# Who makes the weight remainders of the first up stage: GpSimd's 11 given to VectorE

## The chip, the cores and the metric

The kernel runs on the 8 cores of one Trainium2 chip. Each core computes a window of the tokens by itself, with no exchange between cores. The time is that of the device from start to end, which the slowest core sets, in microseconds. Lower is better.

## The reference

A decoder trunk of two layers over 1024 tokens of width 1024. Layer 0 mixes tokens by retention, layer 1 by sliding-window attention with sinks; each is followed by a gated feed-forward part with a causal convolution of width 3. Every part stands between modulated norms. What matters here is the feed-forward part, whose up projection is 1024 to 2 x 2816 and whose down projection is 2816 to 1024:

```
def conv_ffn(h, w_up, conv_w, conv_b, w_down):
    S = h.shape[1]
    u = h @ w_up
    u_pad = jnp.pad(u, ((0, 0), (CONV_WIDTH - 1, 0), (0, 0)))
    uc = conv_b + sum(conv_w[j] * u_pad[:, j:j + S] for j in range(CONV_WIDTH))
    gate, val = jnp.split(uc, 2, axis=-1)
    return (jax.nn.silu(gate) * val) @ w_down
```

The modulation vectors are products of silu(c) with matrices of the same size as the weights, of which 14 vectors of 1024 are made.

## The kernel before

**Split products.** All data is float32. A product is made of rounded parts: the weight tile is split into a high part (rounded to the fp32r type) and a remainder (the tile less its high part), and so are the activations. TensorE then makes three matmuls for each 128x128 block: high by high, high by remainder, remainder by high (`three`, L427 to L429). In layer 1 two do, over a moving operand of both parts (`two`, L433 and L434).

**The stream.** A core reads all weights once, as 224 tiles (n = 0 to 223) of 128x1024 float32, 512 KB each, each holding 8 blocks. Between them, at places given by `UNITS_BEFORE`, come 112 units: 128x1024 pieces of the modulation matrices, which VectorE multiplies with the row c and sums (L1232, one column of a modulation vector each). SyncE issues all these transfers in one fixed order into raw buffers, seven of them from the first up stage on; before it refills one it waits until the piece in it was used (`used`). Of each weight tile, ScalarE makes the high part (L882, `feed` of the scalar block) into one of NW = 3 buffers `w_split`, once TensorE has finished the tile three before. Then the remainder is made by VectorE (L1249) or, for tiles in the set `ON_POOL`, by GpSimd (L1810). `USED` records which engine's semaphore counts the piece, and TensorE (`w_ready`) and SyncE wait on that one.

**The stages**, by first tile: queries, gates and keys from 0, tokens from 32, values from 40 (N_V), retention output from 56 (N_OUT), the first up stage from 72 (N_UP0, 44 tiles), the first down stage from 116 (N_DOWN0, 22 tiles), shared keys and values from 138 (N_KV), queries from 142, attention output from 150, the second up stage from 158, the second down stage from 202. `ON_POOL` takes every tile with n % 4 == 3 from 40 to 137 and from 202 on: 30 tiles, of which 11 (75, 79, ..., 115) are in the first up stage and 5 in the first down stage.

**The first up stage.** Tile 72 + 2f holds gate columns, tile 73 + 2f value columns, f from 0 to 21. TensorE makes each tile's 24 matmuls of 260 columns into one of four PSUM banks; the first two tiles are interleaved block by block, since they wait for the layer's input (`first_pieces`). The order of work on each engine is written out by hand:

- ScalarE (`up_window`), for each tile: the high part of the tile two further on; then, when TensorE is done with this tile, the convolution's last tap with its bias out of PSUM (L1097); after a gate tile the high part of the gated product of f - 1 (L1107), after a value tile the silu of the gate (L1103).
- VectorE (`ffn`), for each tile: `feed(n_up + i + 2)`, which is the remainder of the tile two further on unless that is in `ON_POOL`, with the unit due ahead of it (one in four tiles, ahead of tiles 73, 77, ...); then the two other taps of this tile (`taps`, L1675 and L1676), which wait for ScalarE's L1097 and free the bank.
- GpSimd (`ffn`), for each f: its remainder, if there is one up to tile 75 + 2f; the product of gate and value (L1836), when both are ready; its remainder for the next matmuls (L1838), after ScalarE's L1107.

So one group of four tiles has four remainders, eight taps, one unit, two gate-times-value products. The layer's input ahead of the stage ends with GpSimd's L1828. In the first down stage there is one unit ahead of each of tiles 117 to 128.

Of the kernel before, what the change touches and what calls it, by code (L numbers as in the profile page):

```python
# [68 lines left out]
N_V = N_XT + KT  # L69
N_OUT = N_V + 4 * RH  # L70
N_UP0 = N_OUT + 2 * KT
N_DOWN0 = N_UP0 + 2 * FT
N_KV = N_DOWN0 + FT
# [3 lines left out]
N_DOWN1 = N_UP1 + 2 * FT  # L77
N_W = N_DOWN1 + FT
# [32 lines left out]
STREAM, PLACE = _stream_order()  # L111
NW = 3

ON_POOL = {n for n in range(N_V, N_W) if n % 4 == 3 and not N_KV <= n < N_DOWN1}

PLACES = [(PLACE[N_UP0], 7), (PLACE[N_XT + 2], 5), (0, 3)]

# [17 lines left out]
def _used():  # L135

    made, count = [], {"unit": 0, "vector": 0, "pool": 0}
    for kind, n in STREAM:
        who = "unit" if kind == "unit" else "pool" if n in ON_POOL else "vector"
        count[who] += 1  # L140
# [38 lines left out]
def trunk(nc, x_d, xt_d, c_d, cols_d, stream_d, sinks_d, rel_d, hot_d, tab_d, ktab_d, qtab_d, pos_d, kmask_d, out):  # L179
# [5 lines left out]
    with ctx:  # L185
# [1028 lines left out]
        def _(v):  # L1214
# [12 lines left out]
            def units(count):  # L1227

                for u in range(united[0], min(united[0] + count, len(VECTORS) * KT)):
                    i = STREAM.index(("unit", u))  # L1230
                    r = landed(v, i)
                    v.scalar_tensor_tensor(r, r, 1.0, c_row, ALU.mult, ALU.mult,  # L1232
                                           accum_out=mods[:, u:u + 1]).then_inc(unit_used, 1)
                    united[0] += 1
                    if u % KT == KT - 1:
                        used(v, i)
                        m = slice(u + 1 - KT, u + 1)
                        link(v.tensor_tensor(mods[:, m], mods[:, m], cols[:, C_ADAB + u + 1 - KT:C_ADAB + u + 1],
                                             ALU.add))

            def feed(n):

                while fed[0] <= min(n, N_W - 1):
                    m = fed[0]
                    if not N_XT <= m < N_V:
                        units(sum(UNITS_BEFORE.get(i, 0) for i in range(m + 1)) - united[0])
                    if m not in ON_POOL:
                        v.wait_ge(w_hi, m + 1)
# [536 lines left out]
        def _(gp):  # L1785
# [18 lines left out]
            def feed(n):  # L1804

                while fed[0] <= min(n, N_W - 1):
                    m = fed[0]
                    if m in ON_POOL:
                        gp.wait_ge(w_hi, m + 1)
# [185 lines left out]
```

## Time and profile before

| | us |
|---|---|
| median of 3 runs (lowest, highest) | 1007.87 (1007.82, 1008.9) |
| the profiled execution, device time | 1011.49 |
| its span on the slowest core, core 0 | 1009.7 |
| spans of cores 1 to 7 | 1005.3, 1002.2, 997.0, 995.5, 1003.0, 992.8, 1006.1 |
| busy on core 0: TensorE matmuls | 879.1 (87%) |
| VectorE | 728.8 (72%) |
| ScalarE | 445.8 (44%) |
| GpSimd | 201.2 (20%) |
| DMA, mean | 191 GB/s |

The profile is one execution, shown for its slowest core; busy time is the time in which an engine had an instruction at work. In the trace, PE is TensorE's matmuls, PEld its weight loads, DVE is VectorE, ACT is ScalarE, POOL is GpSimd, SP is SyncE, and L1249 is line 1249 of the kernel. An instruction that is blocked after it started is shown as a longer one. Matmuls overlap, so their single durations don't add up to time; the distance of their starts does.

### The profile page before, as it was taken

How to read it: one execution, taken by the hardware profiler on the slowest of the kernel's cores; microseconds unless marked ns; L12 is line 12 of the kernel's file. 1: busy time of each engine (PE TensorE's matmuls, PEld its weight loads, DVE VectorE, ACT ScalarE, POOL GpSimd, SP SyncE). 2: the span in 40 equal slices, each digit the busy share in tenths (PEclk: the TensorE clock that was granted, in tenths of full speed). 3: DMA queues.
4: the chain of work that ended last, by engine and by line, in shares of the span. 5: the costliest groups of instructions: out<-in, count | busy, mean ns of one | idle time of the engine just before them, and what ended most of it. 6: DMA issues, size and time to landing. Idle time of an engine off the chain costs nothing.

```text
span 1009.7 us, 16044 instructions; the slowest of 8 cores (992.8 to 1009.7 us)
## 1 busy us (share of the span) xinstructions
PE 879.1 (87%) x6338; PEld 812.5 (80%) x6338; DVE 728.8 (72%) x1159; ACT 445.8 (44%) x815; POOL 201.2 (20%) x144
## 2 busy tenths in 40 slices
PE   2189889999999989988879999999888787999896
PEld 1068788887899989988869999989776365999885
DVE  3655465877758788976778887786688537899755
ACT  1144451222312223333526666635365434899652
POOL 0000000000000002211147767612000000355422
PEclk9589999999999999998989999999898567999899
DMA  8786764454278889868707676788334014687760
GB/s 237 240 261 176 195 194 111 130 166 125 85 206 268 258 274 287 269 195 263 230 21 224 229 231 236 228 270 295 105 125 138 9 44 124 197 260 264 238 210 23
DMA packets 58914, 192.86 MB, mean 191 GB/s; under 512 B 6101, under 2 KB 13655, under 8 KB 58583
## 3 DMA queue, kind: packets, MB, share of 16 engines
q1 hardware_dynamic: 48384, 176.18, 55.4%
q10 hardware_dynamic: 10455, 15.65, 6.0%
q8 instruction: 50, 0.82, 0.4%
q14 instruction: 25, 0.20, 0.1%
HBM read 188.08 MB, written 3.73 MB: 190 GB/s over the span
## 4 chain that ended last, share of the span: by engine, by line
PE 34%; DVE 31%; DMA 17%; issue 8%; ACT 7%; POOL 3%; ACTq 0%; DVEq 0%; POOLq 0%
DMA raw<-in_stream 15%; DVE w_split L1249 10%; PE ps L427 8%; PE ps L428 8%; PE ps L429 8%; DVE raw L1232 5%; ACT w_split L882 4%; PE ps L842 2%; DMA x_keys<-in_x 2%; PE ps L785 1%; DVE conv L1675 1%; PE ps L666 1%; PE ps L433 1%; DVE squares L1525 1%; POOL w_split L1810 1%
## 5 line engine op out<-in xcount | busy, mean ns | idle before, releaser
L1249 DVE TENSOR_TENSOR w_split<-raw,w_split 128x1024 fp32r<-128x1024 f32 x194 | 249.1, 1288 | 98.2 <-ACT w_split L882 96.9
L882 ACT ACTIVATE w_split<-raw 128x1024 fp32r<-128x1024 f32 x224 | 234.4, 1052 | 141.1 <-DMA raw<-in_stream 86.1
L427 PE MATMUL ps<-tokens,w_split 128*128 128x260 f32 (+1 forms) x448 | 145.8, 326 | 35.0 <-DVE w_split L1249 29.8
L1232 DVE SCALAR_TENSOR_TENSOR raw<-raw,c_row 128x1024 f32<-128x1024 f32 x112 | 142.7, 1284 | 40.6 <-DMA raw<-in_stream 40.3
L1810 POOL TENSOR_TENSOR w_split<-raw,w_split 128x1024 fp32r<-128x1024 f32 x30 | 73.6, 2453 | 420.1 <-ACT w_split L882 420.0
L429 PE MATMUL ps<-tokens,w_split 128*128 128x260 f32 (+1 forms) x448 | 143.0, 319 | 0.0
L428 PE MATMUL ps<-tokens,w_split 128*128 128x260 f32 (+1 forms) x448 | 142.5, 318 | 0.0
L427 PEld LDWEIGHTS ps<-tokens,w_split 128*128 128x128 f32 x448 | 86.3, 193 | 44.4 <-DVE w_split L1249 32.8
L427 PE MATMUL ps<-h_layer,w_split 128*128 128x260 f32 x384 | 109.6, 285 | 9.6 <-POOL h_layer L1828 4.9
L428 PE MATMUL ps<-h_layer,w_split 128*128 128x260 f32 x384 | 108.5, 283 | 0.0
L429 PE MATMUL ps<-h_layer,w_split 128*128 128x260 f32 x384 | 108.5, 283 | 0.0
L428 PEld LDWEIGHTS ps<-tokens,w_split 128*128 128x128 f32 x448 | 86.6, 193 | 5.9
L429 PEld LDWEIGHTS ps<-tokens,w_split 128*128 128x128 f32 x448 | 86.4, 193 | 5.3
L433 PE MATMUL ps<-h_layer,w_split 128*128 128x260 f32 x352 | 88.5, 292 | 2.2 <-DVE h_layer L1610 1.3
L434 PE MATMUL ps<-h_layer,w_split 128*128 128x260 f32 x352 | 86.9, 284 | 0.0
L427 PEld LDWEIGHTS ps<-h_layer,w_split 128*128 128x128 f32 x384 | 72.3, 188 | 12.5 <-issue 4.5
L427 PE MATMUL ps<-scores,w_split 128*128 128x260 f32 (+1 forms) x256 | 73.5, 287 | 6.3 <-DVE w_split L1249 6.3
L1836 POOL TENSOR_TENSOR conv<-conv 128x260 f32<-128x260 f32 (+1 forms) x44 | 62.8, 1427 | 54.0 <-DVE conv L1676 54.0
L428 PE MATMUL ps<-scores,w_split 128*128 128x260 f32 (+1 forms) x256 | 72.8, 284 | 0.0
L429 PE MATMUL ps<-scores,w_split 128*128 128x260 f32 (+1 forms) x256 | 72.7, 284 | 0.0
L429 PEld LDWEIGHTS ps<-h_layer,w_split 128*128 128x128 f32 x384 | 72.3, 188 | 0.0
L428 PEld LDWEIGHTS ps<-h_layer,w_split 128*128 128x128 f32 x384 | 72.2, 188 | 0.0
(210 smaller groups left out, 2025.4 us busy)
## 6 DMA issues: line engine op xcount, KB each, us to landing
raw<-in_stream SPq DMA_DIRECT2D x328, 512.0 KB, 5.1
raw<-in_xt SPq DMA_DIRECT2D x8, 512.0 KB, 5.5
x_keys<-in_x ACTq DMA_DIRECT2D x2, 1528.0 KB, 12.0
gs_dram<-spare ACTq DMA_DIRECT2D x16, 130.0 KB, 3.8
silu_g<-gs_dram ACTq DMA_DIRECT2D x1, 2080.0 KB, 11.2
x_keys<-in_x ACTq DMA_DIRECT2D x1, 1040.0 KB, 15.4
qtab<-in_qtab ACTq DMA_DIRECT2D x1, 1040.0 KB, 9.8
bias_dram<-bias_row ACTq DMA_DIRECT2D x1, 1040.0 KB, 13.1
```

Source lines behind the costliest of these rows:

```text
L427: pe.matmul(o, wh, xh, start=first, stop=False)
L428: pe.matmul(o, wh, xl, start=False, stop=False)
L429: return pe.matmul(o, wl, xh, start=False, stop=last)
L433: pe.matmul(o, wh, x, start=first, stop=False)
L434: return pe.matmul(o, wl, x, start=False, stop=last)
L666: pe.matmul(bank(5)[:, 0:3 * P], ident, tab[:, 0:3 * P], start=True, stop=True)
L842: last = pe.matmul(bank(4 + b)[HD * half:HD * half + HD, 0:W], vtok[0:rows, j, b, P * t + HD * half:P * t + HD * half + HD], pT[0:rows, g ...
L882: act.activation(w_r[:, m % NW, 0, :], landed(act, PLACE[m]), ACT.Copy).then_inc(w_hi, 1)
L1232: v.scalar_tensor_tensor(r, r, 1.0, c_row, ALU.mult, ALU.mult, accum_out=mods[:, u:u + 1]).then_inc(unit_used, 1)
L1249: v.tensor_tensor(w_r[:, m % NW, 1, :], landed(v, PLACE[m]), w_r[:, m % NW, 0, :].bitcast(F32), ALU.subtract).then_inc(raw_used, 1)
L1810: gp.tensor_tensor(w_r[:, m % NW, 1, :], landed(gp, PLACE[m]), w_r[:, m % NW, 0, :].bitcast(F32), ALU.subtract).then_inc(raw_used_pool, 1)
L1836: gp.tensor_tensor(m, m, conv[:, f % 2, 0, 0:n_tok], ALU.mult).then_inc(f_mul, 1)
```

## The change

The set of tiles whose remainder GpSimd makes loses those of the first up stage. VectorE's `feed` makes these 11 remainders instead, each at the tile's turn in its order, so all 44 of the stage are its own. The counts in `USED` follow by themselves. 19 tiles stay on GpSimd: 8 before the stage, 5 in the first down stage, 6 in the second.

```diff
--- before
+++ after
@@ -111,7 +111,7 @@
 STREAM, PLACE = _stream_order()
 NW = 3
 
-ON_POOL = {n for n in range(N_V, N_W) if n % 4 == 3 and not N_KV <= n < N_DOWN1}
+ON_POOL = {n for n in range(N_V, N_W) if n % 4 == 3 and not (N_UP0 <= n < N_DOWN0 or N_KV <= n < N_DOWN1)}
 
 PLACES = [(PLACE[N_UP0], 7), (PLACE[N_XT + 2], 5), (0, 3)]
```

## Rows read from the trace of the kernel before

**Rows 1.** The page of the slowest core: its span and the chain that ended last.
```profile
span 1009.7 us, 16044 instructions; the slowest of 8 cores (992.8 to 1009.7 us)
...
PE 34%; DVE 31%; DMA 17%; issue 8%; ACT 7%; POOL 3%; ACTq 0%; DVEq 0%; POOLq 0%
```
**Rows 2.** Busy us (and instructions) by engine in stretches; last: clock, DMA share, GB/s.
```profile
528.00:540.00 12.00, 11.18 (x93) 10.97 (x92) 9.72 (x14) 7.96 (x15) 8.59 (x6) 1.00 0.62 207
540.00:648.00 108.00, 108.00 (x900) 108.00 (x900) 87.01 (x124) 70.27 (x112) 76.61 (x48) 1.00 0.70 226
648.00:708.00 60.00, 56.22 (x460) 55.18 (x460) 43.88 (x54) 27.63 (x41) 15.93 (x8) 1.00 0.87 275
```
**Rows 3.** The chain that ended last, from 540 to 648 us alone.
```profile
by line: PE ps L428 32.8%; PE ps L429 32.7%; PE ps L427 32.6%; DVE raw L1232 1.1%; ACT conv L1097 0.5%; DVE conv L1675 0.5%; issue 0.4%; DVE conv L1676 0.0%
```
**Rows 4.** Timeline, TensorE: start us, us, then [idle before <- what ended it]; cores 0, 6.
```profile
530.10 0.39 PE L427 MATMUL ps<-h_layer,w_split 128*128 128x260 f32 x1 [0.82 <-POOL w_split L1810]
...
518.72 0.39 PE L427 MATMUL ps<-h_layer,w_split 128*128 128x260 f32 x1 [0.86 <-POOL w_split L1810]
```
**Rows 5.** Groups by line, 516 to 648 us; VectorE's remainders as min/median/max ns.
```profile
L1249 DVE TENSOR_TENSOR w_split<-raw,w_split x32: 1215/1564/1792, 523.0 to 644.8; 128x1024 fp32r<-128x1024 f32 x32
...
L1836 POOL TENSOR_TENSOR conv<-conv 128x260 f32<-128x260 f32 x21 | 35.0, 1667 | 21.7 <-DVE conv L1676 21.7
L1810 POOL TENSOR_TENSOR w_split<-raw,w_split 128x1024 fp32r<-128x1024 f32 x11 | 26.5, 2413 | 4.3 <-ACT w_split L882 4.3
```
**Rows 6.** Timeline at the stage's entry: VectorE, then ScalarE, then GpSimd.
```profile
527.20 0.48 DVE L1676 SCALAR_TENSOR_TENSOR conv<-ps,cols,conv 128x258 f32<-128x258 f32 x1
...
529.34 1.79 DVE L1249 TENSOR_TENSOR w_split<-raw,w_split 128x1024 fp32r<-128x1024 f32 x1 [0.25 <-ACT w_split L882]
...
533.18 1.69 DVE L1249 TENSOR_TENSOR w_split<-raw,w_split 128x1024 fp32r<-128x1024 f32 x1
...
526.54 1.05 ACT L882 ACTIVATE w_split<-raw 128x1024 fp32r<-128x1024 f32 x1
...
536.17 0.57 ACT L1097 ACTIVATE conv<-ps,cols 128x260 f32<-128x260 f32 x1 [1.06 <-PE ps L429]
...
527.67 2.38 POOL L1810 TENSOR_TENSOR w_split<-raw,w_split 128x1024 fp32r<-128x1024 f32 x1 [2.32 <-ACT w_split L882]
```
**Rows 7.** Timeline of one group of four tiles: VectorE, ScalarE, GpSimd.
```profile
591.54 1.23 DVE L1249 TENSOR_TENSOR w_split<-raw,w_split 128x1024 fp32r<-128x1024 f32 x1
...
597.39 0.49 DVE L1675 SCALAR_TENSOR_TENSOR conv<-ps,cols,conv 128x259 f32<-128x259 f32 x1 [1.65 <-ACT conv L1097]
...
598.64 1.75 DVE L1249 TENSOR_TENSOR w_split<-raw,w_split 128x1024 fp32r<-128x1024 f32 x1 [0.25 <-ACT w_split L882]
...
593.90 0.57 ACT L1097 ACTIVATE conv<-ps,cols 128x260 f32<-128x260 f32 x1 [1.05 <-PE ps L429]
...
595.78 1.04 ACT L882 ACTIVATE w_split<-raw 128x1024 fp32r<-128x1024 f32 x1
...
599.67 0.57 ACT L1097 ACTIVATE conv<-ps,cols 128x260 f32<-128x260 f32 x1 [1.06 <-PE ps L429]
...
596.90 2.41 POOL L1810 TENSOR_TENSOR w_split<-raw,w_split 128x1024 fp32r<-128x1024 f32 x1 [0.20 <-ACT w_split L882]
```
**Rows 8.** Waits from 648 to 700 us (total, times, longest), then timeline, VectorE and GpSimd.
```profile
PE ps L427 <- POOL w_split L1810: 1.9, 2, 1.3
...
ACT w_split L882 <- DMA raw<-in_stream: 15.9, 7, 3.5
...
655.62 3.42 DVE L1232 SCALAR_TENSOR_TENSOR raw<-raw,c_row 128x1024 f32<-128x1024 f32 x1
...
655.46 2.49 POOL L1810 TENSOR_TENSOR w_split<-raw,w_split 128x1024 fp32r<-128x1024 f32 x1 [1.18 <-ACT w_split L882]
```

## The prediction, on record before the result

> **What bounds the kernel now.** I read the page first: the slowest core spans 1009.7 us and its chain that ended last is mixed, TensorE 34%, VectorE 31%, DMA 17% [rows 1]. A mixed chain says that each stage has a limit of its own, so I went to the busy time by stretch. In the first up stage, from 540 to 648 us, TensorE is busy 108.00 of 108.00 us at a granted clock of 1.00, beside 87 us of VectorE, 77 of GpSimd and 70 of ScalarE [rows 2]. The chain confined to that stretch agrees: 98% of it is the three matmul lines [rows 3]. TensorE never sits idle there, on any remainder, whoever makes it. Only the entry has a gap: from 528 to 540 TensorE is busy 11.18 of 12.00 us [rows 2], and the one idle time that makes this is the first matmul of the fourth tile at 530.10 us, held 0.82 us by GpSimd's remainder. It is 0.86 us on core 6, the fastest [rows 4], and between these two on the other six. After the stage, from 648 to 708, TensorE loses 3.8 us [rows 2].
>
> The pace of TensorE: ScalarE's L1097 takes a finished tile out of PSUM, and where it waits for TensorE its start marks a tile's end. Its starts at 593.90 and 599.67 are two tiles apart [rows 7]: 5.77 us, 2.885 us a tile, 11.54 us for a group of four tiles with one ON_POOL tile.
>
> **The change part by part.** It takes 11 remainders (tiles 75, 79, ... 115) from GpSimd and puts them on VectorE. Nothing is added elsewhere; the engines' queues keep their order, and the two waits on the tile (TensorE's before its matmuls, SyncE's before it refills the raw buffer) now look at VectorE's count.
>
> Removed from GpSimd: 11 of 2413 ns, 26.5 us [rows 5]. Added to VectorE: 11 of its own L1249. These ran between 1215 and 1792 ns, median 1564 [rows 5]. I take 1.22 us each, 13.4 us in all, since the long ones are those that met GpSimd: the one at 598.64 lasts 1.75 us and lies over GpSimd's remainder of 596.90 to 599.31 [rows 7]; the one at 529.34 lasts 1.79 us over that of 527.67 to 530.05 [rows 6]. The ends are 1.22 and 1.79 us, 13.4 and 19.7 us in all. VectorE also gets back about 0.55 us a group, since that long one has nothing to meet any more. So VectorE's work rises from 87.0 in 108 us, which is 9.3 in a group of 11.54, to 9.9 or 10.5, or 11.1 at the blocked price: under TensorE's 11.54 in each case.
>
> Load alone doesn't settle it; the order does. In each group VectorE stands idle 1.65 us ahead of the taps at 597.39 [rows 7], waiting for ScalarE's L1097. In the queue the new remainder comes just before these taps. Its high part is copied by ScalarE from 595.78 to 596.83 [rows 7], so the remainder would run from about 597.0 to 598.2. The taps (two instructions, 0.49 us each, 0.93 us together) start at 598.2 instead of 597.4 and end at 599.1 instead of 598.4. The next remainder, which at present runs 598.64 to 600.39, then runs 599.1 to 600.3. By 600.3 VectorE stands where it stood before, and the displacement of 0.8 us does not reach the next group. TensorE wants the added tile at the end of the tile before it, about 599.55; it is there at 598.2 instead of 599.31. Margin grows from 0.2 to 1.3 us, so the steady part is worth nothing in either direction: TensorE's 108 us of matmuls hide it. If that cover were gone, the price would be up to 13.4 us.
>
> At the entry ScalarE's high copy of the fourth tile ends at 527.59, and VectorE's second tap ends at 527.68, so VectorE is free [rows 6]. The remainder runs to 528.9 instead of 530.05, and TensorE is done with the third tile at 530.10 - 0.82 = 529.28 [rows 4]. So **all 0.82 us goes**, and 0.4 us is to spare. What is late next? The second tile after, 77, whose remainder now ends at 534.87 [rows 6] (GpSimd's second product blocks it). The tile ahead of it ends just before the L1097 of 536.17, at about 536.0 [rows 6], and with the gain at 535.2. A margin of 0.3 us is left where there was 1.1, and the remainder itself moves little: GpSimd's gate-times-value product in front of it must now wait for the remainder of tile 76, which ends about 531.0 instead of 531.13. I count this as no stall; bound from below, if VectorE came 0.3 to 0.5 us later than I have it, 0.2 us of the gain would be lost.
>
> The down stage. Here TensorE waits 1.9 us for GpSimd's remainders, and ScalarE waits 15.9 us for transfers [rows 8]. The tiles of this stage on GpSimd stay there. The large block at its start, VectorE's column product that lasts 3.42 us over GpSimd's 2.49 us remainder [rows 8], concerns tile 119, which isn't touched. Transfers start when a raw buffer comes free, and all of these releases are set by TensorE's pace, 0.82 us earlier on all cores alike. The raw buffer of each added tile comes free another 1.1 us sooner, but the DMA engines are only 0.70 busy through the stage [rows 2], so that buffer's next transfer just lands earlier and waits. I take 0; the ends are +0.8 (the saturated stretch gives the gain back) and -2.5 (all the idle time of 648 to 708 but the 1.3 us at its first wait goes).
>
> Sum: 0.82 gained at entry + 0 in the steady part + 0 behind = 0.8 us. The profiled execution took 1011.49 us around its span of 1009.7, so 1010.7 for it; the median of the runs shown is 1007.87, 0.36% below that execution, and 0.8 us is the same on it: **1007.0 us**.
>
> A rule from the Trainium skill on those collisions, SBUF — State Buffer, section "SBUF: two separate sides": VectorE (with two SBUF inputs) and GpSimd take a common port pair as an exclusive lock for a whole instruction, and whoever started first blocks the other. The trace agrees in its sizes: 1.79, 1.75 and 3.42 us where an unblocked one has 1.22. The rule speaks for the change (11 holds of 2.4 us go) and against it (11 holds of 1.2 us come, in front of GpSimd's products). By it alone the sum is what it is above; its bad half is the first rival.
>
> **The rivals.**
> Slower: *the added remainder holds up GpSimd's products, and these hold up ScalarE.* The chain is: taps, GpSimd's product, ScalarE's copy L1107, and behind it in ScalarE's queue the high copy of a tile that TensorE wants. For it: the products already average 1667 ns [rows 5], of which most is blocked time, as GpSimd needs 2413 ns for four times the columns, so about 0.6 us for one. Also the remainder after a column product ends at 591.54 + 1.23 = 592.8, one us before TensorE wants it (593.9 less a little) [rows 7]. Against it: in my order nothing is displaced beyond 600.3. It decides from a displacement of 1.0 us in the steady part (0.3 us at entry). Should each of the remaining 10 groups lose between 0.1 us (1.14 of added work less the 1.0) and 0.9 (another 0.8 of blocked product), that is 1 to 9 us; middle 5, less the 0.8 gained: **1012.1 us**.
>
> Faster by more: *earlier free buffers relieve the saturated transfers of the down stage.* For it: TensorE's losses there start from transfers. Against it: DMA is 0.70 busy before, so there is no queue to shorten. It would give up to 2.5 more: **1004.6 us**.
>
> No gain: *the down stage's transfers don't move with the stage* and swallow the 0.8 us: **1007.9 us**. For it: DMA is busy 0.87 between 648 and 708 [rows 2]. Against it: the releases that start these transfers move with TensorE.
>
> **How the numbers follow.** Forecast 0.65, no gain 0.17, slower 0.09, faster by more 0.09. Under 0.2%, that is 2.0 us, a difference of this kernel can't be told from none. The forecast and the no-gain case both lie within it (0.82), and I take 0.02 off for the forecast's outer edge on the fast side: same 0.80, faster 0.11, slower 0.09. The likeliest case's own range is 1006.2 to 1007.9. The range for 8 in 10 takes in the no-gain case with the 1.1 us by which the runs of before differ, and nearly all of the faster case, which runs from 1004.6 up: 1004.9 to 1009.0.
>
> **What would show it.** Right: TensorE still busy 108 of 108 us in the same stretch of the up stage and no wait of its fourth tile; 44 remainders on L1249 there with a median near 1.22; in each group VectorE idle about 1.3 us ahead of the added remainder and hardly ahead of the taps, which start 0.8 us later in the group; GpSimd's products no longer than before. Wrong: any wait of TensorE for L1249 between 530 and 648, above all at tile 77 or on the tile after a column product (the slower rival), or down-stage waits whose sum moved by more than 1 us (the other two).

## The result, and the profile after

| | us |
|---|---|
| before, median of 20 runs (lowest, highest) | 1009.78 (1007.26, 1057.17) |
| after, median of 20 runs (lowest, highest) | 1006.52 (1002.72, 1055.17) |
| ratio after / before, 95% interval | 0.9969 (0.9957 to 0.998) |

The change is worth 3.1 us by this ratio, between 2.0 and 4.3. The highest times are those of slow runs (in the kernel after, with cores at a mean granted clock of 0.81 to 0.91 where the other runs have 0.92 to 0.94), and the ratio leaves them out. The forecast was 0.8 us, 1007.0 us, with 0.80 of the chance on "not to be told from none" and 0.11 on faster. The direction is right and the median of 1006.52 lies in the range of 1004.9 to 1009.0, but the size is not right, and that the time came so near is in part luck: the forecast started from 1007.87, the median of three runs, where that of 20 is 1009.78. From its own start, 3.1 us less would be 1004.7, just outside the range. What follows separates the part of the 3.1 us that the traces account for from the part that they don't.

The page of the kernel after, of its slowest core, now core 5: the span (1009.7 before [rows 1]) and the chain that ended last. Spans of cores 0 to 7: 1003.9, 999.6, 1002.6, 999.0, 997.0, 1005.3, 996.1, 1002.8.

```profile
span 1005.3 us, 16044 instructions; the slowest of 8 cores (996.1 to 1005.3 us)
...
PE 53%; DVE 22%; DMA 9%; issue 7%; ACT 5%; POOL 2%; ACTq 1%; DVEq 0%; POOLq 0%
```

The chain has gone from 34% to 53% TensorE, but before one reads that as a gain of the change: this chain runs on another core, and in the stages ahead of the change it takes another path. The stages themselves are the surer view. Here are their lengths on each core, from the start of a stage's first matmul to that of the next stage's first (for the two down stages to the start of their own last matmul on L427 or L433), as the mean over the eight cores and the range.

| | first matmul of the up stage, mean (latest core) | first up stage | first down stage | from there to the second up stage | second up stage | second down stage |
|---|---|---|---|---|---|---|
| before | 510.3 (516.8) | 131.75 (131.7 to 131.8) | 66.9 (65.1 to 68.3) | 137.3 | 91.3 | 52.0 |
| after | 511.5 (514.2) | 130.69 (130.6 to 130.7) | 66.5 (64.6 to 68.2) | 137.3 | 91.1 | 52.0 |

The first up stage is shorter on every core, by 1.06 us, where the cores of one kernel differ by 0.1 us. The only other stage that clearly moved is the second up stage, by 0.2 us. The down stage scatters by 3 us between the cores of one run, and the start of the up stage by 11 us between them before and 5.5 after, although the kernels are the same up to there.

Inside the up stage, core 0, busy us in two stretches (columns as in [rows 2]), then the chain that ended last and TensorE's waits in the stage:

```profile
528.00:540.00 12.00, 12.00 (x102) 12.00 (x101) 10.69 (x17) 7.58 (x13) 6.04 (x5) 1.00 0.78 255
...
540.00:640.00 100.00, 100.00 (x834) 100.00 (x833) 86.53 (x124) 65.97 (x107) 43.24 (x35) 1.00 0.74 231
```

```profile
by line: PE ps L428 33.5%; PE ps L429 33.3%; PE ps L427 33.2%
```

```profile
PE ps L427 <- POOL h_layer L1828: 4.9, 4, 2.5
```

From 528 to 540, TensorE is now busy 12.00 of 12.00 us (11.18 in [rows 2]), and the only waits of the stage are those for its input, as before. The chain is 100% TensorE. VectorE is busy 86.5 us in 100. From 540 to 640 of the kernel before it is busy 81.3, so an added remainder costs it 0.6 us a group net, not 1.22.

VectorE's remainders in the stage (min/median/max ns), and GpSimd's gate-times-value products:

```profile
L1249 DVE TENSOR_TENSOR w_split<-raw,w_split x44: 1212/1217/1767, 520.1 to 644.9; 128x1024 fp32r<-128x1024 f32 x44
...
L1836 POOL TENSOR_TENSOR conv<-conv 128x260 f32<-128x260 f32 x21 | 33.6, 1598 | 57.7 <-DVE conv L1676 57.7
```

The 44 remainders have a median of 1217 ns, where those of the kernel before (33, of which the trace has 32) had 1564 [rows 5]; five still last 1.7 us or more, over one of GpSimd's small operations. The Trainium skill, SBUF — State Buffer, section "SBUF: two separate sides", says that VectorE with two SBUF inputs and GpSimd lock each other out for whole instructions. The trace agrees: with GpSimd's 2.4 us operations gone, the long remainders that lay over them are gone too. GpSimd's products changed little, 1598 ns from 1667.

The entry, VectorE's timeline on core 0 (the stage begins 2.9 us earlier here than in the trace before). The second tap, the added remainder of tile 75, the remainder of 76, and that of 77:

```profile
524.27 0.49 DVE L1676 SCALAR_TENSOR_TENSOR conv<-ps,cols,conv 128x258 f32<-128x258 f32 x1
524.70 1.22 DVE L1249 TENSOR_TENSOR w_split<-raw,w_split 128x1024 fp32r<-128x1024 f32 x1
...
526.77 1.22 DVE L1249 TENSOR_TENSOR w_split<-raw,w_split 128x1024 fp32r<-128x1024 f32 x1
...
530.03 1.70 DVE L1249 TENSOR_TENSOR w_split<-raw,w_split 128x1024 fp32r<-128x1024 f32 x1
```

Tile 75's remainder starts 0.43 us after the second tap and ends at 525.92. Tile 77's ends at 531.73 and TensorE doesn't wait for it.

One group of the steady part, VectorE, then ScalarE: the added remainder at 581.03, the taps behind it, the next remainder, the next taps; ScalarE's high copy of the added tile between its L1097.

```profile
581.03 1.23 DVE L1249 TENSOR_TENSOR w_split<-raw,w_split 128x1024 fp32r<-128x1024 f32 x1 [1.08 <-ACT w_split L882]
582.18 0.48 DVE L1675 SCALAR_TENSOR_TENSOR conv<-ps,cols,conv 128x259 f32<-128x259 f32 x1
...
583.10 1.22 DVE L1249 TENSOR_TENSOR w_split<-raw,w_split 128x1024 fp32r<-128x1024 f32 x1
584.72 0.49 DVE L1675 SCALAR_TENSOR_TENSOR conv<-ps,cols,conv 128x259 f32<-128x259 f32 x1 [0.41 <-ACT conv L1097]
...
578.35 0.57 ACT L1097 ACTIVATE conv<-ps,cols 128x260 f32<-128x260 f32 x1 [1.06 <-PE ps L429]
...
579.96 1.04 ACT L882 ACTIVATE w_split<-raw 128x1024 fp32r<-128x1024 f32 x1
581.23 0.57 ACT L1097 ACTIVATE conv<-ps,cols 128x260 f32<-128x260 f32 x1 [0.23 <-PE ps L429]
...
584.12 0.57 ACT L1097 ACTIVATE conv<-ps,cols 128x260 f32<-128x260 f32 x1 [1.06 <-PE ps L429]
```

In the kernel before, the L1097 that the taps at 597.39 [rows 7] wait for is this one:

```profile
596.79 0.57 ACT L1097 ACTIVATE conv<-ps,cols 128x260 f32<-128x260 f32 x1
```

The added remainder fills the idle time, VectorE has 1.08 us left ahead of it, and by the next taps it waits for ScalarE again (0.41 us at 584.72). The displacement has died out there, within the group, as forecast. It was 0.35 us (the taps at 582.18 start 0.95 us after their L1097 does, where those at 597.39 started 0.60 us after theirs), not 0.8. Part of this is that ScalarE made the high copy sooner, 1.61 us after the L1097 at 578.35, where it was 1.88 us after the one at 593.90 [rows 7].

### The profile page after: what moved, and what is told of

Read it like the earlier page. It is cut to its first block, busy times and chain, and to the rows that moved or that the text cites. A ratio compares the mean times of both kernels' runs of the same rounds, so it can differ in the third digit from the quotient of the medians.

```text
span 1005.3 us, 16044 instructions; the slowest of 8 cores (996.1 to 1005.3 us)
## 1 busy us (share of the span) xinstructions
PE 881.3 (88%) x6338; PEld 817.0 (81%) x6338; DVE 735.3 (73%) x1170; ACT 446.4 (44%) x815; POOL 166.7 (17%) x133
## 4 chain that ended last, share of the span: by engine, by line
PE 53%; DVE 22%; DMA 9%; issue 7%; ACT 5%; POOL 2%; ACTq 1%; DVEq 0%; POOLq 0%
PE ps L427 14%; PE ps L429 14%; PE ps L428 14%; DVE w_split L1249 9%; DMA raw<-in_stream 8%; ACT w_split L882 3%; DMA pos<-in_pos 2%; DVE raw L1232 2%; PE ps L842 2%; PE ps L433 1%; PE ps L785 1%; PE ps L434 1%; PE ps L666 1%; DVE conv L1675 1%; DVE squares L1525 1%
## 5 line engine op out<-in xcount | busy, mean ns | idle before, releaser
L1249 DVE TENSOR_TENSOR w_split<-raw,w_split 128x1024 fp32r<-128x1024 f32 x205 | 256.3, 1254 | 99.5 <-ACT w_split L882 96.8
L427 PE MATMUL ps<-tokens,w_split 128*128 128x260 f32 (+1 forms) x448 | 148.3, 331 | 31.2 <-DVE w_split L1249 26.8
L1232 DVE SCALAR_TENSOR_TENSOR raw<-raw,c_row 128x1024 f32<-128x1024 f32 x112 | 146.8, 1320 | 34.2 <-DMA raw<-in_stream 33.8
L429 PE MATMUL ps<-tokens,w_split 128*128 128x260 f32 (+1 forms) x448 | 145.4, 325 | 0.0
L428 PE MATMUL ps<-tokens,w_split 128*128 128x260 f32 (+1 forms) x448 | 145.1, 324 | 0.0
L427 PEld LDWEIGHTS ps<-tokens,w_split 128*128 128x128 f32 x448 | 88.9, 198 | 39.3 <-DVE w_split L1249 28.5
L427 PE MATMUL ps<-h_layer,w_split 128*128 128x260 f32 x384 | 109.4, 285 | 8.7 <-POOL h_layer L1828 4.9
L1810 POOL TENSOR_TENSOR w_split<-raw,w_split 128x1024 fp32r<-128x1024 f32 x19 | 46.7, 2456 | 407.4 <-ACT w_split L882 407.3
L428 PEld LDWEIGHTS ps<-tokens,w_split 128*128 128x128 f32 x448 | 89.3, 199 | 5.9
L429 PEld LDWEIGHTS ps<-tokens,w_split 128*128 128x128 f32 x448 | 89.1, 199 | 5.3
L433 PE MATMUL ps<-h_layer,w_split 128*128 128x260 f32 x352 | 88.6, 293 | 1.9 <-DVE h_layer L1610 1.0
L427 PEld LDWEIGHTS ps<-h_layer,w_split 128*128 128x128 f32 x384 | 72.3, 188 | 11.4 <-issue 4.4
L427 PE MATMUL ps<-scores,w_split 128*128 128x260 f32 (+1 forms) x256 | 73.1, 286 | 2.3 <-DVE w_split L1249 2.3
```

The costliest lines, as they stand in the source:

```text
L427: pe.matmul(o, wh, xh, start=first, stop=False)
L428: pe.matmul(o, wh, xl, start=False, stop=False)
L429: return pe.matmul(o, wl, xh, start=False, stop=last)
L433: pe.matmul(o, wh, x, start=first, stop=False)
L1249: v.tensor_tensor(w_r[:, m % NW, 1, :], landed(v, PLACE[m]), w_r[:, m % NW, 0, :].bitcast(F32), ALU.subtract).then_inc(raw_used, 1)
L1810: gp.tensor_tensor(w_r[:, m % NW, 1, :], landed(gp, PLACE[m]), w_r[:, m % NW, 0, :].bitcast(F32), ALU.subtract).then_inc(raw_used_pool, 1)
```

## The experiments

Theory A: TensorE is the bound of the stage, the gain is the one wait at the fourth tile, and its cost is the idle time plus what the matmul pipeline needs to start again. Theory B: 2 us more come from the other ten remainders, through VectorE or the down stage. In the first eight kernels below, cores 2 to 7 had a mean granted clock of about 0.82 (cores 2, 3) or 0.88 in the up stage, against 1.00 (2.4 GHz) on cores 0 and 1, and the totals stood at 1029 to 1034 us; so the stage is read on cores 0 and 1 there. (In one of them, that with every second tile doubled, cores 4 to 7 had 0.98 to 1.00.)

**The kernel before, unchanged.**

> The kernel before once more, unchanged, timed as if it were a change: it shows what the comparison calls a difference when there is none. Both theories: ratio 1.000, and 131.7 us on every core from the first matmul of the first up stage to the first of the down stage. If its ratio is as far as 0.2% from 1, the excess of the change over 1 us is within what chips and runs do.

Ratio 1.0008 (0.9983 to 1.0032); up stage 131.7 us on cores 0 and 1. The comparison invents no difference, but with an interval this wide it can't tell 2 us. A comparison of this kind near full clock was not made.

**The first of the eleven alone.**

```
-ON_POOL = {... if n % 4 == 3 and not N_KV <= n < N_DOWN1}
+ON_POOL = {... if n % 4 == 3 and not (n == N_UP0 + 3 or N_KV <= n < N_DOWN1)}
```

> Only tile 75, the first of the 11, goes to VectorE; the other ten stay on GpSimd. Theory A (the gain is the wait at the fourth tile, 0.82 us of idle that with the restart of the matmul pipeline costs 1.08 us): the up stage is 130.7 us on every core as in the kernel after, and the total is 1.1 us lower than before, ratio 0.999. Theory B (part of the 3.1 us comes from the other ten, through VectorE or the down stage): ratio near 1 less a part, at most a third of the 3.1 us here.

Ratio 1.0006 (0.9983 to 1.003); up stage 131.3 us on both cores: 0.4 us gained, neither theory's number. Where the other 0.7 us went, TensorE's timeline and GpSimd's, core 0:

```profile
532.05 0.39 PE L427 MATMUL ps<-h_layer,w_split 128*128 128x260 f32 x1 [0.41 <-POOL w_split L1810]
...
529.60 2.40 POOL L1810 TENSOR_TENSOR w_split<-raw,w_split 128x1024 fp32r<-128x1024 f32 x1 [0.20 <-ACT w_split L882]
```

The wait at tile 75 is gone and there is a new one, for GpSimd's remainder of tile 79, 0.41 us. This is what stood next in line. In the kernel before, GpSimd's remainder of tile 79 ends 0.33 us before TensorE's first matmul on it:

```profile
539.01 2.40 POOL L1810 TENSOR_TENSOR w_split<-raw,w_split 128x1024 fp32r<-128x1024 f32 x1 [0.21 <-ACT w_split L882]
...
541.74 0.28 PE L427 MATMUL ps<-h_layer,w_split 128*128 128x260 f32 x1
```

So a TensorE that comes 1.08 us earlier, while GpSimd's remainder comes only 0.2 us earlier (counted from the stage's start), finds it late. The starts of the matmuls around this wait are 0.68 and 0.23 us apart instead of 0.12 each, which is 0.67 us for a wait shown as 0.41. At tile 75 of the kernel before, they are 1.10 and 0.22: 1.08 us for a wait shown as 0.82. And 1.08 less 0.67 is the 0.4 us gained.

**The other ten without the first.**

```
-ON_POOL = {... if n % 4 == 3 and not N_KV <= n < N_DOWN1}
+ON_POOL = {... if n % 4 == 3 and not (N_UP0 + 3 < n < N_DOWN0 or N_KV <= n < N_DOWN1)}
```

> The ten tiles 79 to 115 go to VectorE, tile 75 stays on GpSimd. Theory A: the wait of 0.82 us stays, the up stage keeps its 131.7 us, ratio 1.000. Theory B: the up stage keeps 131.7 us too, but the down stage is shorter by 1 to 2 us on the slowest core, ratio 0.998.

Ratio 1.0004 (0.9982 to 1.0026). Up stage 131.7 and 131.8 us. TensorE's one wait for GpSimd's remainder in it, core 0:

```profile
PE ps L427 <- POOL w_split L1810: 0.8, 1, 0.8
```

The ten alone give nothing in the up stage. They are worth 0.67 us there only once the first has moved.

**The first two.**

```
-ON_POOL = {... if n % 4 == 3 and not N_KV <= n < N_DOWN1}
+ON_POOL = {... if n % 4 == 3 and not (N_UP0 <= n < N_UP0 + 8 or N_KV <= n < N_DOWN1)}
```

> Tiles 75 and 79 go to VectorE, the nine from 83 on stay on GpSimd. With tile 75 alone, TensorE met GpSimd's remainder of tile 79 0.41 us late and lost 0.67 of its 1.08 us again. Theory A1 (tile 79 is a one-time hazard: the work before it still runs behind the entry's burst): up stage 130.7 us on cores at full clock, no wait for L1810. Theory A2 (each GpSimd remainder has 0.2 us of margin against the old pace, so the next one takes the wait over): a wait of 0.4 us at tile 83, up stage 131.3 us.

Up stage 130.9 us, between the two: the next GpSimd remainder, tile 83, holds TensorE by steps of 0.29 and 0.23 us between matmul starts instead of 0.12 each, 0.28 us. So the hazard dies away along the stage, 1.08, 0.67, 0.28, and each of the first two tiles moved took one term away. The third term must go with tile 83 or a later one, since the whole change gives 1.06 us; which, wasn't tried.

**The added remainders made twice.** How much cover is left?

```
                     if m not in ON_POOL:
                         v.wait_ge(w_hi, m + 1)
+                        if N_UP0 + 3 < m < N_DOWN0 and m % 4 == 3:
+                            mark(v.tensor_tensor(bank(6, 2), landed(v, PLACE[m]),
+                                                 w_r[:, m % NW, 0, :].bitcast(F32), ALU.subtract))
```

> The changed kernel, in which VectorE makes each of the ten remainders 79 to 115 twice (once more into two idle PSUM banks, ahead of the real one): 1.2 us more VectorE work in each group of four tiles, 11.2 of 11.54 us in all. Theory A (only the load counts, as long as it is under TensorE's 11.54 us): up stage still 130.7 us. Rival (order counts: a displacement over 1.0 us ahead of the taps reaches the tile after a column product): TensorE waits for L1249 in most groups, stage longer by 1 to 9 us.

Up stage 137.9 and 137.8 us, 7.2 us more, though VectorE's load fits: the rival on the order holds. TensorE's waits for L1249 (L1252 here) in the stage on core 0, then the ring of work on VectorE, ScalarE and GpSimd, and the matmuls that wait for it:

```profile
PE ps L427 <- DVE w_split L1252: 4.2, 10, 0.4
```

```profile
561.17 1.23 DVE L1250 TENSOR_TENSOR ps<-raw,w_split 128x1024 f32<-128x1024 f32 x1 [1.13 <-ACT w_split L882]
...
569.76 0.48 DVE L1679 SCALAR_TENSOR_TENSOR conv<-ps,cols,conv 128x258 f32<-128x258 f32 x1
570.16 1.21 DVE L1252 TENSOR_TENSOR w_split<-raw,w_split 128x1024 fp32r<-128x1024 f32 x1
...
573.42 1.23 DVE L1250 TENSOR_TENSOR ps<-raw,w_split 128x1024 f32<-128x1024 f32 x1 [1.13 <-ACT w_split L882]
574.56 1.22 DVE L1252 TENSOR_TENSOR w_split<-raw,w_split 128x1024 fp32r<-128x1024 f32 x1
...
570.38 1.60 POOL L1839 TENSOR_TENSOR conv<-conv 128x260 f32<-128x260 f32 x1 [2.14 <-DVE conv L1679]
...
572.02 0.42 ACT L1107 ACTIVATE gated_ffn<-conv 128x260 fp32r<-128x260 f32 x1 [1.79 <-POOL conv L1839]
572.35 1.04 ACT L882 ACTIVATE w_split<-raw 128x1024 fp32r<-128x1024 f32 x1
...
563.58 0.39 PE L427 MATMUL ps<-h_layer,w_split 128*128 128x260 f32 x1 [0.45 <-DVE w_split L1252]
...
575.84 0.39 PE L427 MATMUL ps<-h_layer,w_split 128*128 128x260 f32 x1 [0.45 <-DVE w_split L1252]
```

Ten waits, one in each group, 0.6 us lost at the first and 0.7 at the others. It isn't the tile behind the column product that is late, as the prediction's rival had it (but for once, at 594.09, and by 0.2 us), but the doubled tile itself, ready at 575.78. Its start hangs on a ring: the remainders and taps that VectorE does without a pause from 561.17 to 570.25, GpSimd's product at 570.38 (blocked by VectorE's remainder of 570.16, so 1.60 us long), ScalarE's L1107 and high copy, and again VectorE, at 573.42. The group takes 12.26 us (waits at 563.58 and 575.84), 0.72 more than TensorE's 11.54. Of the 1.14 us added (two starts on VectorE, 573.42 and 574.56) 0.72 came out, so the ring of the changed kernel had 0.42 us to spare, an estimate that takes the rest of the ring as unchanged. On cores 4 to 7, whose tiles take longer at the lower clock, the same kernel's up stage is 138.0 to 138.8 us against 138.0 to 139.9 in two runs of the changed kernel at such clocks (a_all and d_all below): covered.

**Twice at every second tile.**

The same edit with `m % 2 == 1`.

> The same with every second remainder from 77 on made twice: 2.4 us more per group, 12.4 us against TensorE's 11.54. Both theories: VectorE becomes the bound and the stage grows by some 10 groups x 0.9 = 9 us, with waits for L1249; less would say that blocked time in VectorE's rows is not load.

Up stage 149.0 to 149.4 us on all cores, 18.5 us more, twice the 9 us that the load gives. Core 0, busy us in a stretch of the stage (columns as above), and two of its waits, one group apart:

```profile
540.00:640.00 100.00, 90.45 (x720) 87.38 (x720) 90.99 (x123) 54.52 (x90) 41.32 (x30) 1.00 0.64 196
...
560.41 0.39 PE L427 MATMUL ps<-h_layer,w_split 128*128 128x260 f32 x1 [0.90 <-DVE w_split L1252]
...
573.79 0.39 PE L427 MATMUL ps<-h_layer,w_split 128*128 128x260 f32 x1 [0.90 <-DVE w_split L1252]
```

VectorE is at 91.0 of 100 us, so it isn't full when it is the cause; the ring has waits on the other engines in it. This is why the load was the wrong measure of the cover. The ring gives the right one: a group now takes 13.38 us (560.41 to 573.79), one added instruction more than the 12.26 of the kernel before this, and ten groups of two added instructions less the 0.42 us to spare are 10 x (2 x 1.14 - 0.42) = 18.6 us. Measured are 18.5.

**The change itself, four times.**

> The change itself, timed beside its parts on the same chip. Theory A: up stage 130.7 us, total 1.1 us lower, ratio 0.999. Theory B: 3.1 us lower again, ratio 0.997, and the sum of what the first tile and the other ten give.

Ratio 0.9993 (0.9963 to 1.0022), up stage 130.7 and 130.6 us.

> The change again, for the total. Theory A (all of it is the 1.08 us at the fourth tile): 1.1 us lower, ratio 0.999. Theory B (3.1 us, as first timed): ratio 0.997.

Ratio 1.0008 (0.9978 to 1.0038), up stage 130.6 and 130.7 us.

> The change once more, for the total. Theory A (1.08 us on every core): ratio 0.999, up stage 130.7 us. Theory B (3.1 us): ratio 0.997.

With all cores near full clock again (totals near 1007 us): ratio 0.9978 (0.9954 to 1.0001), up stage 130.6 or 130.7 us on all eight cores.

> The change a last time for the total, since 3.1 us and 2.2 us were measured where the traces of all cores show 1.08 us in the up stage and no other stage shorter. Theory A (1.08 us, the rest is how the slowest core's start and the shared transfers fall from run to run): ratio 0.998 to 1.000, mean over the cores' spans 1 us lower. Theory B (a real 2.5 to 3 us): ratio 0.997, mean over the cores 2.5 us lower too.

Ratio 0.998 (0.9962 to 0.9999), up stage the same. The mean over the cores' spans and runs falls by 0.2 us in the third of these (to 999.3) and by 1.0 us in the fourth (1002.1 from 1003.0), each known to about 0.5 us: both fit the 1 us that the traces show for a core, and neither fits 2.5. The slowest core's span falls by 2.0 and 2.2 us (1004.7 from 1006.7 and 1008.3 from 1010.5), known to 0.8 or 0.9. The further 1 to 2 us would be in how far the slowest core stands behind the mean, 5.5 and 6.3 us against 7.2 and 7.5 before, but they are less than twice their error. Whether anything narrows that, and what, these runs don't show.

**The five tiles of the first down stage moved too.**

```
-ON_POOL = {... if n % 4 == 3 and not N_KV <= n < N_DOWN1}
+ON_POOL = {... if n % 4 == 3 and not N_UP0 <= n < N_DOWN1}
```

> The change, and the five tiles of the first down stage (119 to 135) go to VectorE as well; GpSimd makes remainders only before the first up stage and in the last stage. Theory A (what waits for GpSimd there is held by GpSimd's 2.4 us and by the column product it blocks for 3.4 us): the down stage shortens by 1 to 2 us on every core, in which transfers land no sooner. Rival (the transfers set that stage's end, whoever makes the remainder): down stage as before, 65 us on the earlier core of each pair and 68 us on the later. Up stage 130.7 us in both.

Ratio 0.9956 (0.9936 to 0.9977), beside 0.9978 for the change alone. The down stage takes 64.4 us on seven cores and 64.8 on one, where it took 65.1 to 68.3. TensorE's waits for remainders in it, core 2, the kernel before and then this one:

```profile
PE ps L427 <- DVE w_split L1249: 1.9, 2, 1.3
PE ps L427 <- POOL w_split L1810: 1.9, 2, 1.0
```

```profile
PE ps L427 <- DVE w_split L1249: 1.2, 1, 1.2
```

Only the wait at the stage's start is left. Theory A holds, and the rival (the transfers alone set the end) falls: the pieces and their order are the same, and the stage shrank. Two things went together, the remainders made in 2.4 us behind a late transfer and VectorE's block of 3.4 us, and this run doesn't part them.

**No remainder on GpSimd at all.**

```
-ON_POOL = {n for n in range(N_V, N_W) if n % 4 == 3 and not N_KV <= n < N_DOWN1}
+ON_POOL = set()
```

> GpSimd makes no remainder at all; VectorE makes all 224. Up stage 130.7 us, down stage as in the run beside it. Ahead of the first up stage and in the last stage (52.7 us from its first to its last tile, with six tiles on GpSimd) the added VectorE work has no TensorE cover that the chain of waits shows: theory A, last stage the same or up to 1 us shorter as TensorE waits there for GpSimd; rival, 1 to 3 us longer from the added 7 us of VectorE work.

Median of four runs 994.3 us, ratio 0.9864 (0.9818 to 0.9911): 13.7 us less than before, and the best kernel of this study. The second down stage takes 45.9 to 47.5 us instead of 50.3 to 52.9, and the retention output stage 76.2 us in the mean instead of 79.0. Both theories missed: neither expected 5 us from the last stage. Core 0, busy us over its last stage, the kernel before and then this one:

```profile
945.00:998.00 53.00, 46.81 (x355) 45.43 (x354) 33.85 (x38) 27.87 (x48) 16.89 (x11) 0.94 0.47 159
```

```profile
926.00:974.00 48.00, 44.88 (x358) 44.44 (x357) 30.37 (x44) 27.77 (x48) 3.04 (x5) 0.96 0.52 175
```

VectorE does six remainders more and is busy 3.5 us less (30.4, from 33.9). What it isn't blocked by any more shows best in its sums of squares in these stretches, first before, then without GpSimd's remainders:

```profile
L1525 DVE TENSOR_TENSOR squares<-squares 128x130 f32<-128x130 f32 x6 | 8.4, 1401 | 0.7 <-ACT y_gated L1062 0.7
```

```profile
L1525 DVE TENSOR_TENSOR squares<-squares 128x130 f32<-128x130 f32 x6 | 1.7, 291 | 0.7 <-ACT y_gated L1062 0.7
```

TensorE's idle time falls from 6.2 to 3.1 us on every core, which is 3 of the 5 us. Most of the rest is the clock that it was granted. At the stage's start TensorE stands idle, for 3.2 us before and for 2.7 us here, and then for a while has half its clock (1.2 GHz), with its matmuls 0.22 us apart instead of 0.12. In the six us from the restart on, before and here:

```profile
953.00:959.00 6.00, 5.69 (x26) 5.69 (x27) 2.82 (x4) 2.73 (x5) 0.35 (x1) 0.51 0.69 240
```

```profile
933.00:939.00 6.00, 5.96 (x37) 5.96 (x38) 3.22 (x4) 2.75 (x6) 0.00 (x0) 0.72 0.76 244
```

That is 26 matmuls at a granted clock of 0.51 against 37 at 0.72. The lengths of this stage differ from core to core by the same thing. Before, the two cores with 50.3 us have 9 and 10 matmul starts that stand 0.2 us or more behind the last with no wait between, the six with 51.7 to 52.9 us have 27 to 33; here it is 3 or 4 on the cores with 45.9 or 46.0 us and 17 to 20 on those with 47.5. Taken at what each exceeds 0.12 us, an estimate from these rows, that is 1.6 us less in the mean of the cores. So the 5 us are not all the price of the remainders on GpSimd, and how they divide between VectorE's blocks, GpSimd's 2.4 us and the clock this run doesn't part.

## Why the prediction was right or wrong

- *TensorE bounds the steady part, which is worth nothing by itself*: right. 100 of 100 us busy before and after, and the ten tiles alone change nothing there.
- *Added VectorE work of 13.4 us, 1.22 us each, with 0.55 us a group given back*: right, 1217 ns and 0.6 us net. (9.3 + 1.22 - 0.55 is 10.0 a group, not the 9.9 written; 10.0 is what came.)
- *The displacement dies out within the group*: right in the place, 0.35 us instead of 0.8 in size. The idle time ahead of the added remainder is 1.1 us where 1.3 was forecast.
- *All of the entry's 0.82 us goes*: the wait goes, but the term was mis-sized. The idle time that the view shows is smaller than what the wait costs, since the two matmul starts at it are 1.10 and 0.22 us apart instead of 0.12 each: 1.08 us. The stage is 1.06 us shorter.
- *What is late next is tile 77, with 0.3 us of margin*: it isn't late. That was the right question about the whole change; for a part of it the answer is tile 79, and the prediction had read such a margin, 0.2 us (that of tile 99, the smallest of the ten; at tile 79 it is 0.33), without drawing that the first and the later remainders are tied: the first one's 1.08 us needs the next ones moved.
- *The slower rival, from a displacement of 1.0 us in the steady part*: its kind is right and was shown by doubling the work, its place (the tile after a column product) and its threshold are not. The cover is 0.42 us, in a ring over three engines that are those of its chain (taps, product, L1107, high copy); the price beyond it was 7.2 us with ten remainders doubled, inside the 1 to 9 forecast.
- *Nothing behind the stage; 1007.0 us*: this is the step that failed in the total. Measured were 3.1, 2.2 and 2.0 us (0.9969, 0.9978 and 0.998) near full clock. The intervals of the last two hold 1.1 us, that of the first doesn't. Of the rest, the down stage's mean is 0.35 us lower, within its scatter, and the second up stage's 0.2 us lower, whose cause wasn't sought; the remaining part is open, and the last two measurements don't need it. The faster rival's mechanism, earlier free buffers, isn't shown by anything: the down stage kept its 65 to 68 us until its own five tiles were moved.
- *The down stage's tiles on GpSimd*: the prediction read the 3.42 us block there and the 1.9 us of waits and left them, as the change doesn't touch them. They were the larger find: with them moved too, the ratio was 0.9956 where that of the change alone was 0.9978 beside it.

## What to carry to other kernels

Where one engine is full, look for the gain of helping it at the edges of the stage, and take a wait's cost from the distance of the instruction starts around it, not from the idle time shown. When a wait goes, look at the next instance of the same producer as well: one of eleven moved gave 0.4 us, all gave 1.06. Headroom is a property of the ring of engines that hand a tile around, and doubling one instruction measures it; a busy share under 100% does not. And where a stage gains more than its idle time, look at the granted clock behind its longest wait.

## What the runs showed of the hardware that was not expected

Splitting elementwise work between VectorE and GpSimd cost more than it saved here: GpSimd needs 2.41 us where VectorE needs 1.22, and VectorE's own operations that meet one of these stretch (in the up stage remainders to 1.79 us, in the later ones a column product to 3.42 and sums of squares from 0.29 to 2.5). With all 30 remainders back on VectorE, the kernel is 1.4% faster (between 0.9 and 1.8), and VectorE is less busy in the last stage with more to do. The same program on the same chip ran at a granted clock of 1.00 on all cores in the up stage in one set of runs, and at 0.82 to 0.88 on six of them in another, and the total went from 1008.65 to 1029.58 us for the kernel before.
